# A sparse-attention stage cut into units of one key group instead of units that pair both key groups

## The chip, the cores and the metric

One core of one Trainium2 chip. The metric is the device time of one execution in microseconds (us); the time of a kernel is the median of its runs.

## What is computed

The reference is a first block of two layers (gated short convolution, memory attention, sliding-window attention with sinks, gated feed-forward), followed by a second block that combines native sparse attention and retention, all for 512 tokens of width 1024 in 32-bit floats. The change touches only the sparse attention of the second block. There are 8 query heads of width 64 in 2 groups of 4; the four heads of a group share one set of keys and values. Cut to what matters:

```python
# q: (512, 8, 64); kc/vc: 31 compressed keys per group; ks/vs, kw/vw: 512 keys per group
p_c = masked_softmax(einsum('qghd,cgd->qghc', q, kc) * scale, mask_c)
p_s = masked_softmax(q . ks * scale, causal)      # "selected" branch: all blocks here
p_w = masked_softmax(q . kw * scale, causal)      # "window" branch, 512 wide
g = sigmoid(gate)                                 # three gates per head
o = g[0] * (p_c @ vc) + g[1] * (p_s @ vs) + g[2] * (p_w @ vw)
```

With 512 tokens, 8 selection blocks and a window of 512, both long branches are plain causal attention.

## The kernel before, in words

The kernel is one straight program for each engine, ordered by hand and tied together by semaphores. The large products are done in *strips*: strip `n` (0 to 254) multiplies 128 output features with all 512 tokens. TensorE (PE) runs 24 matmuls for it, 8 rounds of three (L1670, L1671, L1672: high times high, high times low, low times high part), each with 512 moving columns. ScalarE (ACT, L653) and VectorE (DVE, L1034) split the weights of later strips into high and low parts meanwhile.

The sparse attention runs between and beside strips 187 to 203. It is cut into 16 *units*, `u` = 0 to 15. `ns_unit(u)` returns the query block `b = u // 4` (128 queries), a bit, the branch `br` (selected or window) and the number of keys, `(b + 1) * 128`. In the kernel before the bit is `jp`, a pair of heads: a unit holds heads `2*jp` and `2*jp + 1` of **both** groups. Queries and keys of group 0 lie on partitions 0 to 63, those of group 1 on partitions 64 to 127.

For every strip of this stage, TensorE's order is: the values of unit `u - 1` (`ns_values`, L2015, and L2021 for the compressed branch if `br` is 1), the transposes of heads 0 and 1 of unit `u` (`ns_turn`, L1993), the scores of unit `u + 1` (`ns_scores_of`), the transposes of heads 2 and 3 of unit `u`, and then the strip, with the transposes of the compressed probabilities (`cmp_turn`, L2003) after its first round if `br` is 1.

- `ns_scores_of` issues four matmuls with a contraction of 64 (L1979), alternating group 0 and group 1, into four banks of PSUM, and then four bf16 matmuls of the identity with the causal mask (L1982), which add the mask to the last 128 keys of each bank. They contract over all 128 partitions.
- `ns_values` issues, for each chunk of 128 keys, one matmul for each group (L2015), 64 output features and 256 columns (two heads of 128 queries); group 0 writes partitions 0 to 63 and group 1 partitions 64 to 127 of PSUM bank 1. L2021 does the same for the 31 compressed keys.

A 32-bit float matmul of the program appears in the trace as two instructions (two passes over the same columns).

Beside this, VectorE takes the maxima of the scores (L1429), ScalarE the exponentials with sums (L901), VectorE inverts the sums and multiplies them with the gates (L1436, L1441), VectorE scales heads 0 and 1 (L1444) and ScalarE heads 2 and 3 (L911), and both copy the transposed probabilities back to SBUF (L1453, L921). `cmp_normalise(g)` (L1413 to L1423) normalises the compressed probabilities of one group on VectorE; before, both groups are done one after the other at strip 188. The first unit, `u` = 0, has a special place at strip 188, in which TensorE waits for the gates, issues the scores of unit 1 and then waits for VectorE's probabilities of unit 0.

Of the kernel before, what the change touches and what calls it, by code (L numbers as in the profile page):

```python
# [26 lines left out]
ALU = mybir.AluOpType  # L27
AX = mybir.AxisListType

P = 128  # L30
# [4 lines left out]
HD = 64  # L35
# [47 lines left out]
NCMP = 31  # L83
CLEN = 32
CSTRIDE = 16
GH = 4
# [11 lines left out]
def build(nc, a, out):  # L98
# [27 lines left out]
    ident = sb("ident", [P, P])  # L126
# [10 lines left out]
    gate_n = sb("gate_n", [P, TB, 24])  # L137
# [259 lines left out]
    def ns_unit(u):  # L397


        return u // 4, u % 4 // 2, u % 2, (u // 4 + 1) * P  # L400
# [71 lines left out]
    with nc.Block() as block:  # L472
# [167 lines left out]
        def _(act):  # L640
# [252 lines left out]
            act.dma_start(rope_r[:], a["rope"][1]).then_inc(rope_in, 16)  # L893

            def ns_exps(u):
                b, jp, br, keys = ns_unit(u)
                act.wait_ge(ns_max, u + 1)
                if u >= 2:
                    act.wait_ge(ns_turned, GH * (u - 1))
                for j in range(GH):  # L900
                    act.activation(p_n[:, u % 2, j, 0:keys], ps[:, 2 + j, 0:keys], ACT.Exp,  # L901
                                   bias=nmx[:, u % 2, j:j + 1], accum_out=den[:, u % 2, j:j + 1])\
                        .then_inc(ns_exp, 1)
# [9 lines left out]

            def ns_evac(u, js):

                b, jp, br, keys = ns_unit(u)
                if u:
                    act.wait_ge(ns_pv, u)
                for j in js:
                    act.wait_ge(ns_turned, GH * u + j + 1)  # L920
                    act.activation(pT_n[:, 0:b + 1, j * P:(j + 1) * P],  # L921
                                   ps[:, 6 + j % 2, 0:keys].rearrange("p (c t) -> p c t", t=P), ACT.Copy)\
                        .then_inc(ns_pTa, 1)

            def ns_out(u):
                b, jp, br, keys = ns_unit(u)
                if jp and br:
# [100 lines left out]
        def _(dve):  # L1028
# [379 lines left out]

            def cmp_normalise(g):
                dve.wait_ge(cm_exp, g + 1)  # L1410
                if g:
                    dve.wait_ge(cm_probs, 5)
# [18 lines left out]

            def ns_normalise(u):

                b, jp, br, keys = ns_unit(u)
                dve.wait_ge(ns_exp, GH * u + GH)
                dve.reciprocal(den[:, u % 2, :], den[:, u % 2, :]).then_inc(ns_den, 1)  # L1436
                dve.wait_ge(ns_den, 2 * u + 1)
                dve.wait_ge(gate_ready, 1)
                gates = gate_n[:, b, :].rearrange("p (g j r) -> p g j r", g=2, j=GH)
                by_group = den[:, u % 2, :].rearrange("p (g j) -> p g j", g=2)  # L1440
                dve.tensor_tensor(by_group, by_group, gates[:, :, 2 * jp:2 * jp + 2, 1 + br], ALU.mult)\  # L1441
                    .then_inc(ns_den, 1)
                dve.wait_ge(ns_den, 2 * u + 2)
                dve.tensor_tensor(p_n[:, u % 2, 0:2, 0:keys], p_n[:, u % 2, 0:2, 0:keys],  # L1444
                                  den[:, u % 2, 0:2].unsqueeze(2).to_broadcast([P, 2, keys]), ALU.mult)\
                    .then_inc(ns_probs_d, 1)

            def ns_evac(u):
                b, jp, br, keys = ns_unit(u)
# [107 lines left out]
            for n in range(N_SECOND, N_END):  # L1557
# [85 lines left out]
        def _(pe):  # L1643
# [326 lines left out]
                    ins.then_inc(cm_scores, 1)  # L1970

            def ns_scores_of(u):
                b, jp, br, keys = ns_unit(u)
                if u:
                    pe.wait_ge(ns_exp, GH * u)
                for j in range(2):
                    for g in range(2):
                        r = slice(HD * g, HD * g + HD)
                        pe.matmul(ps[:, 2 + 2 * g + j, 0:keys], qn[r, 2 * jp + j, b * P:(b + 1) * P],  # L1979
                                  (ks, kw)[br][r, 0:keys], start=True, stop=False)  # L1980
                for k in range(GH):
                    ins = pe.matmul(ps[:, 2 + k, b * P:keys], ident_b, causal, start=False, stop=True)  # L1982
                ins.then_inc(ns_scores, 1)

            def ns_turn(u, js):

                b, jp, br, keys = ns_unit(u)
                pe.wait_ge(*((ns_probs_d, u + 1) if js[0] == 0 else (ns_probs_a, 2 * u + 2)))
                for j in js:
                    if j >= 2:  # L1990
# [4 lines left out]
                    ins.then_inc(ns_turned, 1)  # L1995

            def cmp_turn(u):
                b, jp, br, keys = ns_unit(u)
                pe.wait_ge(ns_pTa, 3 * u + 2)
                pe.wait_ge(cm_probs, 10)  # L2000
                for k in range(GH):
                    head = p_c[:, k // 2, b * GH + 2 * jp + k % 2, :]
                    ins = pe.transpose(ps[0:NCMP, 6, k * P:(k + 1) * P], head, ident[:])  # L2003
                ins.then_inc(cm_turned, 1)

            def ns_values(u):
                b, jp, br, keys = ns_unit(u)
                pe.wait_ge(ns_pTd, u + 1)
                pe.wait_ge(ns_pTa, 3 * u + 3)
                if jp == 0 and br == 0:  # L2010
# [12 lines left out]
                ins.then_inc(ns_pv, 1)  # L2023

            def ret_scores(h):
# [302 lines left out]
```

## Time and profile before

| what | value |
|---|---|
| runs of the kernel before | 1748.61, 1750.02, 1765.98 us |
| median | 1750.02 us |
| time of the profiled execution | 1765.98 us |
| its span, first to last instruction | 1764.2 us |
| mean granted clock of TensorE | 0.982 |
| TensorE matmul busy | 1713.4 us, 97% of the span |
| VectorE, ScalarE, GpSimd busy | 866.1, 574.6, 156.6 us |

The profiled execution is the slowest of the three. A granted clock of 1.00 is TensorE's 2.4 GHz, 0.50 is 1.2 GHz. In the timeline the first column is the start in us from the span's start, the second the length of the row from its first start to its last end, then engine, line, operation, output and inputs, shapes and the count of instructions that the row merges. Matmuls are pipelined, so an instruction's length holds more than its share of the engine: the distance from a row's start to the next row's start is what it takes.

### The profile page before, as it was taken

What the parts mean: (1) busy time and instruction counts of PE and PEld (TensorE: products, weight loads), DVE (VectorE), ACT (ScalarE), POOL (GpSimd) and SP (SyncE); (2) the same over time, 40 slices, a digit from 0 to 9 for tenths busy, and PEclk for the clock granted to TensorE, in tenths of its full rate; (3) what the DMA queues carried; (4) which work ended last, traced back from release to release, by engine and by line L of the source; (5) the groups of instructions that cost most, each with busy time, mean ns of one, the idle gap of its engine ahead of it and who ended that gap; (6) DMA issues with size and microseconds to landing.
All of it is one profiled execution on the core that took longest, in us unless ns stands there. A gap on an engine that the chain in (4) does not pass through costs nothing.

```text
span 1764.2 us, 20811 instructions
## 1 busy us (share of the span) xinstructions
PE 1713.4 (97%) x7846; PEld 1348.0 (76%) x7846; DVE 866.1 (49%) x1089; ACT 574.6 (33%) x964; POOL 156.6 (9%) x146
## 2 busy tenths in 40 slices
PE   7999999999999999999999999999999999999996
PEld 6877888888888775587888888878676777778884
DVE  5665544444433455554444433353476656345433
ACT  5322332222222334533332223220245541233231
POOL 3100200000000001220000001122211001000001
PEclk9999999999999998999999999997999999999997
DMA  5322623333322311022322332251111111232221
GB/s 206 120 72 84 146 86 97 99 100 100 115 82 84 119 60 36 1 96 88 100 98 95 104 115 94 68 194 36 48 61 48 49 60 35 74 107 95 96 84 48
DMA packets 43902, 154.47 MB, mean 88 GB/s; under 512 B 5149, under 2 KB 8894, under 8 KB 43326
## 3 DMA queue, kind: packets, MB, share of 16 engines
q1 hardware_dynamic: 39874, 146.49, 24.9%
q10 hardware_dynamic: 3964, 7.11, 1.8%
q8 instruction: 43, 0.70, 0.2%
q14 instruction: 21, 0.17, 0.0%
HBM read 149.13 MB, written 4.45 MB: 87 GB/s over the span
## 4 chain that ended last, share of the span: by engine, by line
PE 79%; issue 15%; DVE 3%; ACT 1%; POOL 1%; DMA 0%; SPq 0%; ACTq 0%; POOLq 0%; DVEq 0%
PE ps L1670 22%; PE ps L1672 22%; PE ps L1671 22%; PE ps L1857 1%; PE ps L1828 1%; PE ps L1993 1%; PE ps L1979 1%; PE ps L2015 1%; PE ps L1935 1%; PE ps L1699 1%; POOL acc L561 1%; PE ps L1719 1%; PE ps L2039 1%; PE ps L1843 1%; DVE w_lo L1034 0%
## 5 line engine op out<-in xcount | busy, mean ns | idle before, releaser
L1670 PE MATMUL ps<-a_hi,w_hi 128*128 128x512 f32 (+1 forms) x1368 | 549.6, 402 | 13.3 <-DVE a_lo L1039 8.6
L1671 PE MATMUL ps<-a_lo,w_hi 128*128 128x512 f32 (+1 forms) x1368 | 536.1, 392 | 0.0
L1672 PE MATMUL ps<-a_hi,w_lo 128*128 128x512 f32 (+1 forms) x1368 | 535.7, 392 | 0.0
L1034 DVE TENSOR_TENSOR w_lo<-raw,w_hi 128x1024 fp32r<-128x1024 f32 (+1 forms) x254 | 322.6, 1270 | 271.6 <-ACT w_hi L653 266.6
L653 ACT ACTIVATE w_hi<-raw 128x1024 fp32r<-128x1024 f32 (+1 forms) x254 | 272.5, 1073 | 259.1 <-PE ps L1672 259.1
L1670 PEld LDWEIGHTS ps<-a_hi,w_hi 128*128 128x128 f32 (+1 forms) x1368 | 257.8, 188 | 78.6 <-issue 17.4
L1672 PEld LDWEIGHTS ps<-a_hi,w_lo 128*128 128x128 f32 (+1 forms) x1368 | 257.9, 189 | 56.0
L1671 PEld LDWEIGHTS ps<-a_lo,w_hi 128*128 128x128 f32 (+1 forms) x1368 | 258.1, 189 | 52.2 <-issue 2.2
L1060 DVE TENSOR_TENSOR tmp<-ps,rstd 128x512 f32<-128x512 f32 x121 | 83.4, 691 | 164.3 <-PE ps L1672 154.2
L1670 PE MATMUL ps<-g_hi,w_hi 128*128 128x512 f32 x352 | 138.7, 394 | 0.0
L1671 PE MATMUL ps<-g_lo,w_hi 128*128 128x512 f32 x352 | 138.7, 394 | 0.0
L1672 PE MATMUL ps<-g_hi,w_lo 128*128 128x512 f32 x352 | 138.7, 394 | 0.0
L561 POOL TENSOR_TENSOR acc<-acc,sq 128x512 f32<-128x512 f32 (+1 forms) x40 | 50.5, 1264 | 572.8 <-ACT sq L662 571.0
L800 ACT ACTIVATE g_hi<-tmp 128x512 f32 (+1 forms) x44 | 27.8, 632 | 199.7 <-DVE tmp L1228 199.7
L662 ACT ACTIVATE sq<-x 128x512 f32<-128x512 f32 (+1 forms) x40 | 25.1, 631 | 179.4 <-DVE x L1073 173.9
L1671 PEld LDWEIGHTS ps<-g_lo,w_hi 128*128 128x128 f32 x352 | 65.8, 187 | 16.5
L1670 PEld LDWEIGHTS ps<-g_hi,w_hi 128*128 128x128 f32 x352 | 65.8, 187 | 16.2
L1672 PEld LDWEIGHTS ps<-g_hi,w_lo 128*128 128x128 f32 x352 | 65.8, 187 | 16.2
L1039 DVE SCALAR_TENSOR_TENSOR a_lo<-x,gains,a_hi 128x512 fp32r<-128x512 f32 (+1 forms) x40 | 47.7, 1202 | 52.6 <-ACT a_hi L665 52.6
L1073 DVE TENSOR_TENSOR x<-x,ps 128x512 f32<-128x512 f32 (+1 forms) x32 | 22.0, 688 | 100.6 <-PE ps L1672 100.6
L796 ACT ACTIVATE tmp<-tmp 128x512 f32<-128x512 f32 x44 | 27.8, 632 | 123.9 <-DVE tmp L1060 123.9
L1670 PE MATMUL ps<-y_hi,w_hi 128*128 128x512 f32 x128 | 50.8, 397 | 1.0 <-DVE u_s L1060 1.0
(257 smaller groups left out, 1870.4 us busy)
## 6 DMA issues: line engine op xcount, KB each, us to landing
raw<-w SPq DMA_DIRECT2D x143, 512.0 KB, 3.5
raw<-w8b SPq DMA_DIRECT2D x70, 512.0 KB, 3.5
raw<-w_down SPq DMA_DIRECT2D x32, 704.0 KB, 4.0
w<-cmp_w SPq DMA_DIRECT2D x2, 2048.0 KB, 10.8
rel_scratch<-table ACTq DMA_DIRECT2D x1, 2298.0 KB
raw<-w_nsa_o SPq DMA_DIRECT2D x8, 256.0 KB, 2.6
out<-x SPq DMA_DIRECT2D x8, 256.0 KB, 2.0
bias<-rel_scratch ACTq DMA_DIRECT2D x1, 1536.0 KB, 8.6
```

Of the source, the lines that this page charges most:

```text
L561: pool.tensor_tensor(acc[:, 0:cols], acc[:, 0:cols], sq[:, k % 2, 0:cols], ALU.add).then_inc(acc_ready, 1)
L653: act.activation(w_hi[:, slot, 0:w], raw[:, raw_slot, 0:w], ACT.Copy)\
L662: act.activation(sq[:, slot, 0:cols], src, ACT.Square).then_inc(sq_ready, 1)
L796: act.activation(tmp[:, 2 * j, :], tmp[:, 2 * j, :], ACT.Silu).then_inc(silu_ready, 1)
L800: act.activation(g_hi[:, m, :], tmp[:, 2 * j + 1, :], ACT.Copy).then_inc(g_hi_ready, 1)
L1034: dve.tensor_tensor(w_lo[:, slot, 0:w], raw[:, raw_slot, 0:w], w_hi[:, slot, 0:w].bitcast(F32), ALU.subtract).then_inc(w_lo_ready, 1)
L1039: dve.scalar_tensor_tensor(a_lo[:, k, :], x[:, k, :], gains[:, g, bass.ds(k, 1)], a_hi[:, k, :].bitcast(F32), ALU.mult, ALU.subtract)\
L1060: ins = dve.tensor_tensor(dst, ps[:, bank, :], rstd[:], ALU.mult)
L1073: dve.tensor_tensor(x[:, k, :], x[:, k, :], ps[:, bank, :], ALU.add).then_inc(lin_read, 1)
L1670: pe.matmul(o, wh, hi[:, k0 + k, 0:cols], start=start and at == 0, stop=False)
L1671: pe.matmul(o, wh, lo[:, k0 + k, 0:cols], start=False, stop=False)
L1672: ins = pe.matmul(o, wl, hi[:, k0 + k, 0:cols], start=False, stop=stop and at == kt - 1)
```

## The change

The second number that `ns_unit` returns (itself not changed: 0 or 1) is now read as the group `g`. A unit holds all four heads of **one** group and one branch.

```diff
             def ns_scores_of(u):
-                b, jp, br, keys = ns_unit(u)
+                b, g, br, keys = ns_unit(u)
+                r = slice(HD * g, HD * g + HD)
                 if u:
                     pe.wait_ge(ns_exp, GH * u)
-                for j in range(2):
-                    for g in range(2):
-                        r = slice(HD * g, HD * g + HD)
-                        pe.matmul(ps[:, 2 + 2 * g + j, 0:keys], qn[r, 2 * jp + j, b * P:(b + 1) * P],
-                                  (ks, kw)[br][r, 0:keys], start=True, stop=False)
-                for k in range(GH):
-                    ins = pe.matmul(ps[:, 2 + k, b * P:keys], ident_b, causal, start=False, stop=True)
+                for j in range(GH):
+                    pe.matmul(ps[:, 2 + j, 0:keys], qn[r, j, b * P:(b + 1) * P], (ks, kw)[br][r, 0:keys],
+                              start=True, stop=False)
+                    ins = pe.matmul(ps[:, 2 + j, b * P:keys], ident_b, causal, start=False, stop=True)
                 ins.then_inc(ns_scores, 1)
...
             def cmp_turn(u):
-                pe.wait_ge(cm_probs, 10)
-                for k in range(GH):
-                    head = p_c[:, k // 2, b * GH + 2 * jp + k % 2, :]
-                    ins = pe.transpose(ps[0:NCMP, 6, k * P:(k + 1) * P], head, ident[:])
+                pe.wait_ge(cm_probs, 5 * (g + 1))
+                for j in range(GH):
+                    ins = pe.transpose(ps[0:NCMP, 6, j * P:(j + 1) * P], p_c[:, g, b * GH + j, :], ident[:])
                 ins.then_inc(cm_turned, 1)
...
             def ns_values(u):
-                heads = slice(2 * jp * P, 2 * (jp + 1) * P)
+                o = ps[HD * g:HD * g + HD, 1, :]
                 for c in range(b + 1):
-                    for g in range(2):
-                        ins = pe.matmul(ps[HD * g:HD * g + HD, 1, heads], (vs, vw)[br][:, c, g * HD:(g + 1) * HD],
-                                        pT_n[:, c, 2 * g * P:2 * (g + 1) * P],
-                                        start=(br == 0 and c == 0), stop=False)
+                    ins = pe.matmul(o, (vs, vw)[br][:, c, g * HD:(g + 1) * HD], pT_n[:, c, :],
+                                    start=(br == 0 and c == 0), stop=False)
                 if br:
                     pe.wait_ge(cm_pT, u // 2 + 1)
-                    for g in range(2):
-                        ins = pe.matmul(ps[HD * g:HD * g + HD, 1, heads], vc[:, g, :],
-                                        pT_c[:, 2 * g * P:2 * (g + 1) * P], start=False, stop=True)
+                    ins = pe.matmul(o, vc[:, g, :], pT_c[:], start=False, stop=True)
                 ins.then_inc(ns_pv, 1)
```

On VectorE the gates are read as one strided slice of four, and the second `cmp_normalise` comes one strip later:

```diff
             def ns_normalise(u):
-                gates = gate_n[:, b, :].rearrange("p (g j r) -> p g j r", g=2, j=GH)
-                by_group = den[:, u % 2, :].rearrange("p (g j) -> p g j", g=2)
-                dve.tensor_tensor(by_group, by_group, gates[:, :, 2 * jp:2 * jp + 2, 1 + br], ALU.mult)\
-                    .then_inc(ns_den, 1)
+                dve.tensor_tensor(den[:, u % 2, :], den[:, u % 2, :],
+                                  gate_n[:, b, 12 * g + 1 + br:12 * g + 12:3], ALU.mult).then_inc(ns_den, 1)
...
-                if n == NS_FIRST + 1:
-                    cmp_normalise(0)
-                    cmp_normalise(1)
+                if NS_FIRST < n <= NS_FIRST + 2:
+                    cmp_normalise(n - 1 - NS_FIRST)
```

How this moves the instructions. TensorE before, around the values of unit 13, the transposes of unit 14 and the scores of unit 15 (512 keys; `vw` and `kw` are values and keys of the window branch, `pT_n` the transposed probabilities, `qn` the queries):

```order
2884 L2015 MATMUL ps<-pT_n,vw 64x256 x8
2885 L2021 MATMUL ps<-pT_c,vc 64x256 x2
2886 L1993 MATMUL ps<-ident,p_n 128x128 x8
2887 L1979 MATMUL ps<-kw,qn 128x512 x4
2888 L1982 MATMUL ps<-masks 128x128 x4
2889 L1993 MATMUL ps<-ident,p_n 128x128 x8
2890 L1670 MATMUL ps<-a_hi,w_hi 128x512
```

The same place in the changed kernel (L2006 and L2010 are the values, L1986 the transposes, L1973 the scores, L1975 the masks, L1665 the strip):

```order
2974 L2006 MATMUL ps<-pT_n,vw 64x512 x4
2975 L2010 MATMUL ps<-pT_c,vc 64x512
2976 L1986 MATMUL ps<-ident,p_n 128x128 x8
2977 L1973 MATMUL ps<-kw,qn 128x512
2978 L1975 MATMUL ps<-masks 128x128
2979 L1973 MATMUL ps<-kw,qn 128x512
2980 L1975 MATMUL ps<-masks 128x128
2981 L1973 MATMUL ps<-kw,qn 128x512
2982 L1975 MATMUL ps<-masks 128x128
2983 L1973 MATMUL ps<-kw,qn 128x512
2984 L1975 MATMUL ps<-masks 128x128
2985 L1986 MATMUL ps<-ident,p_n 128x128 x8
```

The value matmuls became half as many and twice as wide, all to one half of the output partitions; the score matmuls stayed as many and as wide, all on one half of the partitions, and a mask matmul now stands behind each of them instead of four behind all.

VectorE before, strips 188 and 189, from the first operation of `cmp_normalise(0)` (`d_80` the sums of the compressed probabilities `p_c`, `den` the sums of the units):

```order
514 L1413 TENSOR_REDUCE d_80<-p_c 128x16
515 L1415 TENSOR_SCALAR d_80<-d_80 128x16
516 L1417 RECIPROCAL d_80<-d_80 128x16
517 L1421 TENSOR_TENSOR d_80<-d_80,gate_n 128x16
518 L1423 TENSOR_TENSOR p_c<-p_c,d_80 128x496
519 L1413 TENSOR_REDUCE d_80<-p_c 128x16
520 L1415 TENSOR_SCALAR d_80<-d_80 128x16
521 L1417 RECIPROCAL d_80<-d_80 128x16
522 L1421 TENSOR_TENSOR d_80<-d_80,gate_n 128x16
523 L1423 TENSOR_TENSOR p_c<-p_c,d_80 128x496
524 L1436 RECIPROCAL den<-den 128x4
```

The changed kernel has the second run of five here, just ahead of the sums of unit 2 (L1411 is the reduction, L1434 the reciprocal of `den`):

```order
528 L1368 TENSOR_TENSOR rot_r<-t_122,rope_r 64x512
529 L1411 TENSOR_REDUCE d_80<-p_c 128x16
530 L1413 TENSOR_SCALAR d_80<-d_80 128x16
531 L1415 RECIPROCAL d_80<-d_80 128x16
532 L1419 TENSOR_TENSOR d_80<-d_80,gate_n 128x16
533 L1421 TENSOR_TENSOR p_c<-p_c,d_80 128x496
534 L1434 RECIPROCAL den<-den 128x4
```

Five small operations moved from ahead of unit 1's normalisation to ahead of unit 2's. ScalarE, GpSimd and the DMA queues keep their order.

## Rows read from the trace of the kernel before

**Rows 1.** The page: busy time, share of the span, instructions.
```profile
PE 1713.4 (97%) x7846; PEld 1348.0 (76%) x7846; DVE 866.1 (49%) x1089; ACT 574.6 (33%) x964; POOL 156.6 (9%) x146
```

**Rows 2.** TensorE's waits from 1252 to 1436 us: total, times, longest.
```profile
PE ps L1993 <- DVE p_n L1444: 1.5, 2, 1.3
PE ps L1993 <- DVE pT_n L1453: 1.1, 2, 0.9
```

**Rows 3.** Windows: length, busy time of each engine, granted clock, DMA share, GB/s.
```profile
1190.00:1220.00 30.00, 28.39 (x112) 23.98 (x112) 14.18 (x21) 2.33 (x3) 6.18 (x4) 0.60 0.12 36
...
1271.50:1275.00 3.50, 3.23 (x10) 2.42 (x11) 2.30 (x4) 1.70 (x5) 1.28 (x1) 0.51 0.00 0
1275.00:1436.00 161.00, 159.89 (x951) 114.02 (x950) 107.31 (x146) 84.51 (x216) 19.16 (x15) 1.00 0.16 51
```

**Rows 4.** Timeline of TensorE: scores of unit 14, 512 keys.
```profile
1402.46 1.99 PE L1979 MATMUL ps<-ks,qn 64*128 64x512 f32 x8
...
1403.00 1.02 PE L1979 MATMUL ps<-ks,qn 64*128 64x512 f32 x4
...
1403.86 0.59 PE L1979 MATMUL ps<-ks,qn 64*128 64x512 f32 x2
...
1404.38 0.40 PE L1982 MATMUL ps<-masks 128*128 128x128 bf16 x4
```

**Rows 5.** Timeline of TensorE: scores of a unit with 256 keys.
```profile
1296.93 1.14 PE L1979 MATMUL ps<-ks,qn 64*128 64x256 f32 x8
1298.00 0.40 PE L1982 MATMUL ps<-masks 128*128 128x128 bf16 x4
```

**Rows 6.** Timeline of TensorE: scores of one head group in the first block.
```profile
673.15 1.56 PE L1828 MATMUL ps<-kT,qT 64*128 64x256 f32 x6
674.64 0.86 PE L1857 MATMUL ps<-pT_sw,vn 128*64 128x384 f32 x2
```

**Rows 7.** Timeline of TensorE: values of unit 1 (one chunk), then unit 13 (four chunks).
```profile
1287.77 0.65 PE L2015 MATMUL ps<-pT_n,vw 128*64 128x256 f32 x4
1288.35 0.65 PE L2021 MATMUL ps<-pT_c,vc 31*64 31x256 f32 x4
...
1411.52 1.95 PE L2015 MATMUL ps<-pT_n,vw 128*64 128x256 f32 x16
1413.39 0.65 PE L2021 MATMUL ps<-pT_c,vc 31*64 31x256 f32 x4
1413.97 0.44 PE L1993 MATMUL ps<-ident,p_n 128*128 128x128 f32 x2
```

**Rows 8.** Timeline of TensorE: from a full-width strip to 64-row matmuls and back.
```profile
1258.58 0.39 PE L1671 MATMUL ps<-a_lo,w_hi 128*128 128x512 f32 x1
1258.81 0.40 PE L1672 MATMUL ps<-a_hi,w_lo 128*128 128x512 f32 x1
1259.13 0.63 PE L1966 MATMUL ps<-kc,qn 64*128 64x31 f32 x4
```

**Rows 9.** Timeline of TensorE: scores of unit 1, probabilities of units 0 and 1.
```profile
1269.18 0.71 PE L1979 MATMUL ps<-kw,qn 64*128 64x128 f32 x8 [0.35 <-DVE gate_n L1564]
...
1271.51 0.66 PE L1993 MATMUL ps<-ident,p_n 128*128 128x128 f32 x2 [1.29 <-DVE p_n L1444]
...
1280.29 0.44 PE L1993 MATMUL ps<-ident,p_n 128*128 128x128 f32 x2 [0.25 <-DVE p_n L1444]
```

**Rows 10.** Timeline of VectorE: `cmp_normalise(1)` and what follows it.
```profile
1277.40 0.67 DVE L1413 TENSOR_REDUCE d<-p_c 128x16 f32<-128x496 f32 x1
...
1279.40 0.17 DVE L1436 RECIPROCAL den<-den 128x4 f32<-128x4 f32 x1
```

**Rows 11.** Timeline of VectorE: maxima and probabilities of unit 14.
```profile
1405.35 2.28 DVE L1429 TENSOR_REDUCE nmx<-ps 128x4 f32<-128x2048 f32 x1
...
1411.07 2.27 DVE L1444 TENSOR_TENSOR p_n<-p_n,den 128x1024 f32<-128x1024 f32 x1
```

More of the change, by code:

```diff
@@ L914, in ns_evac @@
             def ns_evac(u, js):
-                b, jp, br, keys = ns_unit(u)
+                b, g, br, keys = ns_unit(u)
                 if u:
@@ L925, in ns_out @@
             def ns_out(u):
-                b, jp, br, keys = ns_unit(u)
-                if jp and br:
+                b, g, br, keys = ns_unit(u)
+                if g and br:
                     act.wait_ge(ns_pv, u + 1)
@@ L1410, in cmp_normalise @@
                 dve.wait_ge(cm_exp, g + 1)
-                if g:
-                    dve.wait_ge(cm_probs, 5)
                 dve.tensor_reduce(d16[:], p_c[:, g], AX.X, ALU.add).then_inc(cm_probs, 1)
@@ L1432, in ns_normalise @@
             def ns_normalise(u):
-                b, jp, br, keys = ns_unit(u)
+                b, g, br, keys = ns_unit(u)
                 dve.wait_ge(ns_exp, GH * u + GH)
@@ L1448, in ns_evac @@
             def ns_evac(u):
-                b, jp, br, keys = ns_unit(u)
+                b, g, br, keys = ns_unit(u)
                 if u:
@@ L1972, in ns_scores_of @@
             def ns_scores_of(u):
-                b, jp, br, keys = ns_unit(u)
+                b, g, br, keys = ns_unit(u)
+                r = slice(HD * g, HD * g + HD)
                 if u:
                     pe.wait_ge(ns_exp, GH * u)
-                for j in range(2):
-                    for g in range(2):
-                        r = slice(HD * g, HD * g + HD)
-                        pe.matmul(ps[:, 2 + 2 * g + j, 0:keys], qn[r, 2 * jp + j, b * P:(b + 1) * P],
-                                  (ks, kw)[br][r, 0:keys], start=True, stop=False)
-                for k in range(GH):
-                    ins = pe.matmul(ps[:, 2 + k, b * P:keys], ident_b, causal, start=False, stop=True)
+                for j in range(GH):
+                    pe.matmul(ps[:, 2 + j, 0:keys], qn[r, j, b * P:(b + 1) * P], (ks, kw)[br][r, 0:keys],
+                              start=True, stop=False)
+                    ins = pe.matmul(ps[:, 2 + j, b * P:keys], ident_b, causal, start=False, stop=True)
                 ins.then_inc(ns_scores, 1)
             def ns_turn(u, js):
-                b, jp, br, keys = ns_unit(u)
+                b, g, br, keys = ns_unit(u)
                 pe.wait_ge(*((ns_probs_d, u + 1) if js[0] == 0 else (ns_probs_a, 2 * u + 2)))
@@ L1997, in cmp_turn @@
             def cmp_turn(u):
-                b, jp, br, keys = ns_unit(u)
+                b, g, br, keys = ns_unit(u)
                 pe.wait_ge(ns_pTa, 3 * u + 2)
-                pe.wait_ge(cm_probs, 10)
-                for k in range(GH):
-                    head = p_c[:, k // 2, b * GH + 2 * jp + k % 2, :]
-                    ins = pe.transpose(ps[0:NCMP, 6, k * P:(k + 1) * P], head, ident[:])
+                pe.wait_ge(cm_probs, 5 * (g + 1))
+                for j in range(GH):
+                    ins = pe.transpose(ps[0:NCMP, 6, j * P:(j + 1) * P], p_c[:, g, b * GH + j, :], ident[:])
                 ins.then_inc(cm_turned, 1)
             def ns_values(u):
-                b, jp, br, keys = ns_unit(u)
+                b, g, br, keys = ns_unit(u)
                 pe.wait_ge(ns_pTd, u + 1)
                 pe.wait_ge(ns_pTa, 3 * u + 3)
-                if jp == 0 and br == 0:
+                if g == 0 and br == 0:
                     pe.wait_ge(oa_ready, b) if b else pe.wait_ge(cmp_ready, 2)
-                heads = slice(2 * jp * P, 2 * (jp + 1) * P)
+                o = ps[HD * g:HD * g + HD, 1, :]
                 for c in range(b + 1):
-                    for g in range(2):
-                        ins = pe.matmul(ps[HD * g:HD * g + HD, 1, heads], (vs, vw)[br][:, c, g * HD:(g + 1) * HD],
-                                        pT_n[:, c, 2 * g * P:2 * (g + 1) * P],
-                                        start=(br == 0 and c == 0), stop=False)
+                    ins = pe.matmul(o, (vs, vw)[br][:, c, g * HD:(g + 1) * HD], pT_n[:, c, :],
+                                    start=(br == 0 and c == 0), stop=False)
                 if br:
                     pe.wait_ge(cm_pT, u // 2 + 1)
-                    for g in range(2):
-                        ins = pe.matmul(ps[HD * g:HD * g + HD, 1, heads], vc[:, g, :],
-                                        pT_c[:, 2 * g * P:2 * (g + 1) * P], start=False, stop=True)
+                    ins = pe.matmul(o, vc[:, g, :], pT_c[:], start=False, stop=True)
                 ins.then_inc(ns_pv, 1)
```

## The prediction

> **What bounds the kernel now.** I read the page first: TensorE is busy for 97% of the span, the next engine, VectorE, for 49% [rows 1]. The share is an average, so I read the stage that the change touches by its windows and its waits. From 1275 to 1436 us TensorE is busy for 159.9 of 161 us at full clock, VectorE for 107.3, ScalarE for 84.5 [rows 3]. TensorE's waits for VectorE's probabilities (L1444) and copies (L1453) in the stage come to 1.5 + 1.1 = 2.6 us [rows 2]. So here nearly every microsecond that TensorE gets or loses is one of the kernel's time, and what the other engines gain or lose counts only if TensorE comes to wait. After that I read TensorE's timeline block by block, always from the start of a row to the start of the next, since an instruction's own length is modelled and overlaps its neighbours.
>
> **Scores: the pairs.** In a unit with 512 keys the eight instructions of L1979 start at 1402.46 and the masks at 1404.38: 1.92 us [rows 4]. The last two start at 1403.86, and between 1403.00 and 1403.86 four start; so they go two by two, one wave of two each 0.43 us. 512 columns in two passes for four heads would be eight times 0.43 if each ran alone; four waves mean that the instruction on partitions 0 to 63 and the one on 64 to 127 share their time. The same at 256 keys: eight instructions in 1298.00 - 1296.93 = 1.07 us [rows 5]. The counterexample stands in the first block, where all heads of a unit lie in one half of the partitions: six instructions of the same shape take 674.64 - 673.15 = 1.49 us [rows 6]. Take off 0.21 us for the start and the end of a block (1.92 - 4 x 0.427) and each of those six costs 0.213 us; eight paired ones cost (1.07 - 0.21) / 8 = 0.108 each. Pairing is worth a factor of two, and after the change all four heads of a unit lie in one half. Each unit then has eight waves for four: 4 x 0.213 x 2 = 1.71 us more at 512 keys, 0.427 us for each 128 keys. Four units of each width: 4 x 0.427 x (1 + 2 + 3 + 4) = **17.1 us**.
>
> **Scores: the masks between them.** Going from full-height matmuls to 64-row ones and back costs something each time. Into them: L1672 to L1966 is 1259.13 - 1258.81 = 0.32 us where the step before was 0.23 [rows 8], so 0.09. The first wave there lasts 1403.00 - 1402.46 = 0.54 instead of 0.43, so its weights were not loaded ahead: 0.11. Out again: 1404.38 - 1403.86 = 0.52 instead of 0.43, so 0.09 [rows 4]. Together 0.29 us a round trip. Before, a unit makes one round trip, since the four masks stand together; now it makes four, since each mask (128 rows high) stands between two score matmuls (64 rows). That is three more in each of 16 units, 48 x 0.29 = **13.9 us**. No row shows single masks in alternation, so this is the least certain term: its ends are 0 (all hidden) and 48 x 0.40 = 19 us (if the mask's own weights, shown at no cost so far, came out at another 0.11). I take 0.29, as each part of it is in a row.
>
> At this place two rules of the Trainium skill are at odds. The rows show the 0.09 us gaps and the 0.11 us of exposed weights [rows 4, 8]. "TensorEngine Tiling (Array Packing)", Key Properties, says that changing the tiling mode, not just the tile, drains the engine; "TensorE: Matmul & The Clock Gate", The mechanism (packing small matmuls), says that weight loads are pulled ahead of running matmuls when they go to other row groups or into the background buffer. By the first the term stands as above; by the second it is near zero, which is the first rival below. The trace agrees with the first.
>
> **Values.** Unit 1 has one chunk of 128 keys: L2015 takes 1288.35 - 1287.77 = 0.58 us. Unit 13 has four: 1413.39 - 1411.52 = 1.87 us [rows 7]. A further chunk costs (1.87 - 0.58) / 3 = 0.43 us for four instructions of 256 columns, which is two waves of 0.215. After, a chunk is two instructions of 512 columns, both on the same half: 0.86 us. So 0.43 more for each chunk, and there are 4 x (1 + 2 + 3 + 4) = 40 chunks: **17.2 us**. The compressed values (1413.97 - 1413.39 = 0.58, one chunk) go the same way: 8 x 0.43 = **3.4 us**. Half as many instructions save nothing that can be seen: 0.215 us a wave is the columns and 2 ns.
>
> **VectorE and ScalarE.** The operations on probabilities, maxima and copies keep their number and shape, and the gates are the same four numbers per row. I cost them at nothing; the cover is TensorE's work, 161 us against 107 [rows 3]. Would a wait replace it? The tightest place is unit 14: maxima from 1405.35 (2.28 us), probabilities of heads 0 and 1 done at 1411.07 + 2.27 = 1413.34 [rows 11], read by the transposes at 1413.97 [rows 7]: 0.6 us of slack. After, the scores end 1.71 + 0.87 = 2.6 us later relative to the step's start, so this chain moves by at most 2.6; but TensorE reaches the transposes 2.6 + 1.7 (values) later, with the compressed values 4.7. The slack grows.
>
> **The moved `cmp_normalise(1)`.** It took VectorE 1279.40 - 1277.40 = 2.0 us [rows 10] ahead of unit 1's probabilities, for which TensorE waited 0.25 us at 1280.29 [rows 9]. Now it stands ahead of unit 2's. What is queued behind it there are the sums and probabilities of unit 2 and TensorE's transposes of them; TensorE comes to these 1.30 (scores) + 0.43 + 0.43 (both values of unit 1) = 2.2 us later than before, which covers the 2.0. I take 0, with ends 0 and 1 us. It gives back the 0.25 us, which the wider values of unit 0 (0.43) would fill anyway: **-0.3**.
>
> **What is hidden in a wait.** In the first step TensorE issues unit 1's scores at 1269.18 and then waits 1.29 us for unit 0's probabilities [rows 9]. Those scores grow by 0.43 + 3 x 0.29 = 1.30 us, all inside the wait: **-1.3**. After that idle time the granted clock was 0.51 in the mean from 1271.5 to 1275.0 [rows 3], nearly all at 1.2 GHz. With the wait filled, this should not happen. It can give back up to half of 3.4 us; since part of it went in a small wait, I take **-1.3** (ends 0 and -1.7).
>
> **The sum.** 17.1 + 13.9 + 17.2 + 3.4 = 51.6; less 0.3, 1.3 and 1.3 makes **+48.7 us**. The profiled execution took 1765.98 us (a span of 1764.2 and 1.8 around it), so its like would take 1814.7. But it is the slowest of three, 16 us above the median; some 12 us of that may be the stretch from 1190 to 1220 us at a mean clock of 0.60 (about 24 us at half speed) [rows 3], which lies ahead of the change. On the median of 1750.02 the forecast is **1798.7 us**, 2.8% more.
>
> **The rivals.**
> - *The alternation is hidden.* Weights are loaded under the running matmul also across the change of height. Then the 13.9 fall away, the first wait is filled by 0.43 only and the half clock stays: 37.7 - 0.7 = +37.0, 1787. For it: columns of 0.43 us are long enough to hide any weights. Against it: the gap of 0.09 us stands at every such change of the stage. 12%.
> - *The clock falls.* TensorE now has 48 more short gaps and half of the array's rows idle in the scores. One more stretch like that from 1190 to 1220 us costs some 12 us: 1811. For it: that stretch was not idle either (28.4 of 30 us busy). Against it: from 1275 to 1436 the clock was 1.00 with 16 such round trips in it. 10%.
> - *A new wait in each step.* If VectorE or ScalarE come late after all, by 1 us in each of 16 steps: 1815. Against it is the slack above. 5%.
> - *Not slower: the pairs never shared the array.* If two instructions on two halves are only issued together and stream one after the other, a lone group loses nothing. Then both pair terms are zero and only the round trips stay: 13.9 less the 1.3 + 0.3 + 1.3 is +11, 1761, within what can be told from no change. It decides from the point where a paired wave of 256 columns takes 0.43 us; [rows 5, 6] give 0.21. 1%.
>
> **How the numbers follow.** The forecast itself, 1792 to 1806, has 72%. Its neighbours at 1787 and 1811 to 1815 are reached by a range of 1784 to 1813. A change under about 1% (17.5 us) can't be told from none in this kernel; slower by more than that is all but the last rival and some unnamed mishap: slower 0.97, within 1% 0.02, faster 0.01.
>
> **What would show it right or wrong.** In the profile after: scores of a 512-key unit start about 4.8 us before the transposes that follow (2.16 before, masks included); each mask matmul starts some 0.52 us after the start of the second pass before it and the next score matmul about 0.15 us after the mask; a chunk of values costs 0.86 us; TensorE's wait of 1.3 us in the first step is gone, and with it the half clock at 1271 us. The stage should be about 49 us longer and everything ahead of it unchanged. I am wrong if the score block has the length of eight waves and no more (3.9 us with the masks), or if TensorE shows waits of over 3 us for VectorE or ScalarE there.

## The result: 2.7% slower, and the profile after

The changed kernel takes 1813.58 us in the median of its first four runs (1799.85, 1799.94, 1827.21, 1829.09), the kernel before 1754.08 beside it. Four further runs took 1800.38, 1805.95, 1812.87 and 1827.25 us. The ratio is 1.0274, with a 95% interval of 1.0212 to 1.0337. One thing must be known to read these: an execution can hold long stretches with TensorE's granted clock at half, the runs near 1828 us do, and the ratio leaves them out. The forecast was 1798.7 us with a range of 1784 to 1813. It meets the two fastest of the first four to 1.3 us; the median of the four, halfway between two near 1800 and two near 1828, lies half a microsecond above the range.

The profiled execution took 1829.09 us and has two such stretches: 28 us ahead of the change, in the place where the kernel before has its own in [rows 3], and 34 us at the start of the stage. The first as a window, columns as in [rows 3]; the second stands below:

```profile
1191.00:1219.00 28.00, 28.00 (x104) 23.62 (x104) 12.08 (x17) 1.22 (x2) 6.15 (x4) 0.51 0.12 38
```

Half of 28 and half of 34 is 31 us. In a later profile of the same kernel, at 1803.0 us, the first is missing and the second is 6.8 us long; the difference between them, 14 + 13.6, is the distance between 1800 and 1828 us.

The page's busy times of the changed kernel, to compare with [rows 1]:

```profile
PE 1778.8 (97%) x7750; PEld 1367.3 (75%) x7750; DVE 867.2 (47%) x1089; ACT 575.0 (31%) x964; POOL 156.6 (9%) x146
```

TensorE has 96 instructions less (40 chunks and 8 compressed blocks, each with two instructions for four) and is busy for 65 us longer. Some 15 of these are the clock's ((34.1 - 3.4) / 2, the stretch at the start of the stage here and in [rows 3]). VectorE and ScalarE are as busy as before. So nothing was added; the same work came to cost more on one engine.

The windows of the changed kernel, first the slow stretch, then from the first values to the last; the same second stretch of the kernel before follows in a fence of its own. Columns as in [rows 3]:

```profile
1256.30:1290.40 34.10, 33.49 (x97) 22.44 (x96) 9.75 (x19) 8.35 (x25) 2.99 (x2) 0.50 0.06 18
1294.12:1496.72 202.60, 202.09 (x822) 116.68 (x821) 104.83 (x136) 80.29 (x203) 19.18 (x15) 1.00 0.12 38
```
```profile
1279.38:1433.40 154.02, 152.91 (x918) 108.43 (x917) 102.62 (x135) 80.62 (x205) 19.16 (x15) 1.00 0.16 50
```

From the values of unit 0 to those of unit 15, all at full clock in both, the change costs 202.6 - 154.0 = 48.6 us. This is the figure to hold the forecast's terms against. The window leaves out the scores of units 0 and 1, so they come to 16.2 (pairs) + 12.2 (42 round trips of 0.29) + 20.6 (values) - 0.3 (the short wait) = 48.7 us. VectorE's busy time differs by 2 us, and TensorE is idle for half a microsecond in 202: no wait came in place of anything.

TensorE's timeline of the changed kernel, scores of unit 15 with 512 keys (L1973 scores, L1975 masks), beside [rows 4]:

```profile
1472.13 1.12 PE L1973 MATMUL ps<-kw,qn 64*128 64x512 f32 x2
1473.18 0.23 PE L1975 MATMUL ps<-masks 128*128 128x128 bf16 x1
1473.34 1.12 PE L1973 MATMUL ps<-kw,qn 64*128 64x512 f32 x2
...
1476.83 0.23 PE L1975 MATMUL ps<-masks 128*128 128x128 bf16 x1
1476.89 1.04 PE L1986 MATMUL ps<-ident,p_n 128*128 128x128 f32 x8
```

One head takes 1.05 us and its mask 0.16, four times: 1476.89 - 1472.13 = 4.76 us where it was 2.16. Two waves alone are 0.85; the other 0.2 are the exposed weights (0.11) and the gap on the way out to the mask (0.09), as in the forecast, and 0.09 of the mask's 0.16 is the gap on the way back in.

The values of unit 14 in the changed kernel, four chunks, beside [rows 7]:

```profile
1483.34 3.65 PE L2006 MATMUL ps<-pT_n,vs 128*64 128x512 f32 x8
1486.92 0.44 PE L1986 MATMUL ps<-ident,p_n 128*128 128x128 f32 x2
```

3.58 us for 1.87, and half the instructions. The compressed values of unit 13:

```profile
1470.11 1.07 PE L2010 MATMUL ps<-pT_c,vc 31*64 31x512 f32 x2
1471.11 1.09 PE L1986 MATMUL ps<-ident,p_n 128*128 128x128 f32 x8
```

1.00 us for 0.58. TensorE's waits from 1240 to 1500 us in the changed kernel are these (compare [rows 2]); the wait of 1.3 us for the probabilities (L1444 before) is gone:

```profile
PE ps L1986 <- DVE pT_n L1449: 0.8, 2, 0.5
PE ps L1973 <- DVE gate_n L1560: 0.3, 1, 0.3
PE ps L1973 <- DVE tmp L1510: 0.2, 1, 0.2
```

### The profile page after: what moved, and what is told of

The parts are those of the page before. It is cut to its first block, busy times and chain, and to the rows that moved or that the text cites. A ratio compares the mean times of both kernels' runs of the same rounds, so it can differ in the third digit from the quotient of the medians.

```text
span 1827.4 us, 20618 instructions
## 1 busy us (share of the span) xinstructions
PE 1778.8 (97%) x7750; PEld 1367.3 (75%) x7750; DVE 867.2 (47%) x1089; ACT 575.0 (31%) x964; POOL 156.6 (9%) x146
## 4 chain that ended last, share of the span: by engine, by line
PE 80%; issue 15%; DVE 2%; POOL 1%; ACT 1%; DMA 0%; SPq 0%; ACTq 0%; POOLq 0%; DVEq 0%
PE ps L1665 22%; PE ps L1666 21%; PE ps L1667 21%; PE ps L1973 3%; PE ps L2006 2%; PE ps L1852 1%; PE ps L1823 1%; PE ps L1986 1%; PE ps L1930 1%; PE ps L1694 1%; POOL acc L561 1%; PE ps L1714 1%; PE ps L2027 1%; PE ps L1961 1%; PE ps L1838 1%
## 5 line engine op out<-in xcount | busy, mean ns | idle before, releaser
L1665 PE MATMUL ps<-a_hi,w_hi 128*128 128x512 f32 (+1 forms) x1368 | 554.1, 405 | 12.9 <-DVE a_lo L1039 8.3
L1665 PEld LDWEIGHTS ps<-a_hi,w_hi 128*128 128x128 f32 (+1 forms) x1368 | 260.0, 190 | 79.2 <-issue 17.7
L1665 PE MATMUL ps<-g_hi,w_hi 128*128 128x512 f32 x352 | 138.7, 394 | 0.0
L1665 PEld LDWEIGHTS ps<-g_hi,w_hi 128*128 128x128 f32 x352 | 65.8, 187 | 16.3
L1665 PE MATMUL ps<-y_hi,w_hi 128*128 128x512 f32 x128 | 50.8, 397 | 1.0 <-DVE u_s L1060 1.0
```

The lines of the kernel that those rows point to most:

```text
L1665: pe.matmul(o, wh, hi[:, k0 + k, 0:cols], start=start and at == 0, stop=False)
```

## The experiments

### The masks behind all scores again

```diff
                 for j in range(GH):
                     pe.matmul(ps[:, 2 + j, 0:keys], qn[r, j, ...], (ks, kw)[br][r, 0:keys], ...)
+                for j in range(GH):
                     ins = pe.matmul(ps[:, 2 + j, b * P:keys], ident_b, causal, start=False, stop=True)
```

> The changed kernel with its four mask matmuls behind the four score matmuls again; units still hold one group. The theory of the forecast: 48 round trips of 0.29 us go, so the score block of a 512-key unit is 8 x 0.427 + 0.21 = 3.6 us and with its masks 3.85 us instead of 4.77, and 0.9 us less for each unit; about 13 us less than the changed kernel, 35 us more than the kernel before. The rival (weights are loaded under the running matmul across the change of height, and the 0.3 us that stand behind each score pair in the changed kernel belong to something that stays): no change against the changed kernel, 49 us more than before.

Measured: 1788.5 us median (1785.2 to 1789.8), 1.0191 of the kernel before (1.0124 to 1.0258), that is some 12 us under the changed kernel's 1800. Its timeline, scores of a 512-key unit:

```profile
1417.14 3.70 PE L1973 MATMUL ps<-ks,qn 64*128 64x512 f32 x8
1420.77 0.40 PE L1976 MATMUL ps<-masks 128*128 128x128 bf16 x4
1421.00 1.05 PE L1987 MATMUL ps<-ident,p_n 128*128 128x128 f32 x8
```

3.86 us with masks. From the first values to the last it takes 189.99 us (the window below), 12.6 less than the changed kernel, for 14 units with three round trips less each: 12.6 / 42 = 0.30 us a round trip. The forecast had 0.29; the rival that hides it falls.

```profile
1267.21:1457.20 189.99, 189.48 (x823) 117.48 (x822) 104.29 (x136) 80.21 (x203) 19.16 (x15) 1.00 0.12 41
```

### The pairs kept, a mask behind each score

```diff
                 for j in range(2):
                     for g in range(2):
-                        r = slice(HD * g, HD * g + HD)
-                        pe.matmul(ps[:, 2 + 2 * g + j, 0:keys], ...)
-                for k in range(GH):
-                    ins = pe.matmul(ps[:, 2 + k, b * P:keys], ident_b, causal, start=False, stop=True)
+                        r, k = slice(HD * g, HD * g + HD), 2 * g + j
+                        pe.matmul(ps[:, 2 + k, 0:keys], ...)
+                        ins = pe.matmul(ps[:, 2 + k, b * P:keys], ident_b, causal, start=False, stop=True)
```

> The kernel before, pairs of both groups kept in the order of issue, but each score matmul followed at once by its mask matmul. The theory of the forecast: a full-height matmul between the two of a pair keeps them from sharing the array, so both score terms come back without the value term: a 512-key score block with masks takes 4.8 us as in the changed kernel, and the kernel takes 17.1 + 13.9 less what the wait in the first step hides (1.3 to 2.6), so +28 to +30 us. The rival (masks only add their round trips and the pairs still overlap): +13.9 less the wait, +12 us.

Measured: 1782.5 us median, 1.0162 (1.0076 to 1.0248); three of four runs at 1780.5 to 1784.3, the fourth at 1807.9. Its timeline has the changed kernel's pattern though both groups are in the unit:

```profile
1413.42 1.12 PE L1979 MATMUL ps<-ks,qn 64*128 64x512 f32 x2
1414.47 0.23 PE L1981 MATMUL ps<-masks 128*128 128x128 bf16 x1
1414.63 1.12 PE L1979 MATMUL ps<-ks,qn 64*128 64x512 f32 x2
```

The stage is 182.97 us, 28.95 more than before, against 16.2 (pairs of units 2 to 15) + 12.6 (42 round trips) = 28.8. A full-height matmul between two halves ends their sharing, so the masks alone bring back the whole score term even with both groups in the unit. What the changed kernel has beyond this one is the values: 202.6 - 183.0 = 19.6 us, or 20.3 us without TensorE's idle time (0.5 and 1.2 us of the two windows), where the forecast's values came to 20.6.

### Only the order of the values and of the scores

In these the pairs are all there, but the instructions of one half come first. Values by whole group:

```diff
-                for c in range(b + 1):
-                    for g in range(2):
+                for g in range(2):
+                    for c in range(b + 1):
                         ins = pe.matmul(ps[HD * g:HD * g + HD, 1, heads], ...)
```

> The kernel before with the values issued for all chunks of group 0 and then for all chunks of group 1; same instructions, other order. If the two halves of the array only overlap for instructions that stand next to each other (in-order start, the theory behind the forecast), a unit of four chunks has 15 waves of 0.215 us for 8: its L2015 block takes 3.4 us instead of 1.87, and the kernel takes 13.8 us more (0.215 x (1 + 3 + 5 + 7) x 4). If each half takes its instructions from a queue of its own that looks far enough ahead, the block stays at 1.87 us and the time does not change.

Measured: 1756.8 us, 1.0019 (0.9986 to 1.0053). The four-chunk block takes 2.79 us, neither the 3.4 nor the 1.87 of the two theories; three chunks take 1.93 for 1.45; one and two chunks are unchanged at 0.58 and 1.02. Four blocks of each length make (0.92 + 0.48) x 4 = 5.6 us, which lies within the interval. Windows of 0.9 us from the start of a four-chunk block, L2015 alone, with the count of instructions that touch each (an instruction over the edge counts in both); this kernel:

```profile
1387.30:1388.20 0.90, 0.88 (x4) 1.00 0.00 0
1388.20:1389.10 0.90, 0.90 (x9) 1.00 0.00 0
1389.10:1390.00 0.90, 0.90 (x7) 1.00 0.00 0
```

and the kernel before:

```profile
1411.50:1412.40 0.90, 0.88 (x8) 1.00 0.00 0
1412.40:1413.30 0.90, 0.90 (x10) 1.00 0.00 0
```

In the first 0.9 us four instructions start instead of eight: group 0 runs alone, and then both run. The second half of the array begins when four of the eight instructions of the first are behind, so that four are still ahead of it in the program. The same rule gives the three chunks: 2 of 6 alone, 4 together, 2 alone are 8 x 0.215 + 0.21 = 1.93 us. The scores by group:

```diff
-                for j in range(2):
-                    for g in range(2):
+                for g in range(2):
+                    for j in range(2):
                         r = slice(HD * g, HD * g + HD)
```

> The kernel before with the scores issued as both heads of group 0, then both heads of group 1, masks behind them as before. In-order start: seven waves for four, a 512-key block of 1.92 + 3 x 0.43 = 3.2 us, and the kernel 0.107 x 3 x (1 + 2 + 3 + 4) x 4 = 12.8 us longer. A queue for each half: the block stays at 1.92 us and the time does not change.

Measured: 1751.9 us, 0.9988 (0.9955 to 1.0021). The block does not change (1407.01 - 1405.08 = 1.93), as here only four instructions of group 0 stand ahead:

```profile
1405.08 1.99 PE L1979 MATMUL ps<-ks,qn 64*128 64x512 f32 x8
1407.01 0.40 PE L1982 MATMUL ps<-masks 128*128 128x128 bf16 x4
```

Values in blocks of two chunks (four instructions) for each group, to test the reach of four:

```diff
-                for c in range(b + 1):
-                    for g in range(2):
+                for c0 in range(0, b + 1, 2):
+                    for g in range(2):
+                        for c in range(c0, min(c0 + 2, b + 1)):
```

> The kernel before with the values in blocks of two chunks: group 0, group 0, group 1, group 1. With values by whole group the second half of the array began when the fifth instruction of the first half did. If the reach is four instructions, this order costs nothing: the four-chunk block stays at 1.87 to 1.9 us. If instead any run of one group costs its share, it takes 2.3 us or more and the kernel is some 3 us longer.

Measured: 1757.1 us median (1748.95 to 1766.44), 1.0000 of the kernel before (0.9963 to 1.0037); the four-chunk block is 1396.18 - 1394.25 = 1.93 us, the three-chunk block 1.45 as before.

```profile
1394.25 2.00 PE L2016 MATMUL ps<-pT_n,vs 128*64 128x256 f32 x16
1396.18 0.44 PE L1993 MATMUL ps<-ident,p_n 128*128 128x128 f32 x2
```

So the pairs need not be neighbours. Neither theory of the first two expectations fits both runs; what the three runs fit is a reach of about four instructions (two matmuls of the program): a half that has work within that distance starts it. Whether the limit counts instructions, matmuls or something that goes with them was not varied. Where a unit holds only one group, as in the changed kernel, there is nothing to find at any distance.

### Both normalisations at strip 188

```diff
...
+                if g:
+                    dve.wait_ge(cm_probs, 5)
...
-                if NS_FIRST < n <= NS_FIRST + 2:
-                    cmp_normalise(n - 1 - NS_FIRST)
+                if n == NS_FIRST + 1:
+                    cmp_normalise(0)
+                    cmp_normalise(1)
```

> The changed kernel with both cmp_normalise calls back at strip 188. The theory of the forecast: the moved operations cost and gain nothing that is seen, since the wait they could shorten (0.25 us at the probabilities of unit 1) is filled by the wider values of unit 0; within 0.3 us of the changed kernel in the stage. The rival (the move is worth its 2.0 us on the path): TensorE waits at unit 1's transposes for 1 to 2 us more than in the changed kernel.

Measured: 1813.3 us median of four (1803.42 to 1832.44), 1.0300 (1.0241 to 1.0358), not to be told from the changed kernel on the same chip (1.0291, below). The question stays open. The profiled execution shows no wait at unit 1's transposes, but most of its strip 188 ran at half clock (7.3 us long instead of 5.6), which hides VectorE's work, and so did the strip in the changed kernel's own profile. What full clock shows in the kernel before comes from the version with the values by group. Up to this place it is the kernel before (unit 0 has one chunk), and it had no slow stretch there:

```profile
1264.13 0.65 PE L2015 MATMUL ps<-pT_n,vs 128*64 128x256 f32 x4
1266.12 0.44 PE L1993 MATMUL ps<-ident,p_n 128*128 128x128 f32 x2 [1.33 <-DVE p_n L1444]
```

There TensorE waits 1.33 us, not 0.25 as in [rows 9]. So at full clock there is a wait that the move could shorten; what it is worth in the changed kernel was not measured.

### The clock

The forecast let a wait of 1.3 us go and the half clock behind it with it. The changed kernel again, and the changed kernel with the masks of unit 0 alone in one piece:

```diff
                 for j in range(GH):
                     pe.matmul(ps[:, 2 + j, 0:keys], ...)
-                    ins = pe.matmul(... causal ...)
+                    if u:
+                        ins = pe.matmul(... causal ...)
+                for j in range(0 if u else GH):
+                    ins = pe.matmul(... causal ...)
```

> The changed kernel itself again, as the standard beside the others on the same chip. By the forecast its executions without the long stretch at half clock take 1750 + 48.7 = 1799 us; a third or so of them near 1827 us, as when it was first timed, if the stretch comes by chance from one execution to the next.

> The changed kernel, but unit 0 alone has its four masks behind its four score matmuls. By the round trips this is worth 3 x 0.29 = 0.9 us. It tests the clock: if the alternation of unit 0, just ahead of the strips with the compressed scores, is what makes the granted clock fall for over 30 us in some executions of the changed kernel (34 us at half in the profiled one), these executions of about 1827 us disappear; if not, about a third of the runs are still there.

> The changed kernel with the masks of unit 0 alone in one piece, again, for the clock. None of its six runs had the long stretch at half clock (about 1827 us). If it has it in any run now, the alternation of unit 0 is not what it takes.

Measured: the changed kernel 1803.5 us median (1801.95 to 1818.93), 1.0291 (1.0242 to 1.0341); the other 1801.2 and again 1807.2 us (1799.99 to 1818.46 in twelve runs). None of these eighteen runs is near 1828 us. But that takes both stretches of the first profile, and a run of 1814 to 1819 us, of which there are six, can have either. The one of them that was profiled (1814.19 us, masks of unit 0 in one piece) has the stretch ahead of the stage, and at its start only 3.4 us at half, as the kernel before has in [rows 3]:

```profile
1190.00:1220.00 30.00, 30.00 (x110) 25.22 (x110) 11.44 (x16) 1.22 (x2) 6.15 (x4) 0.55 0.11 36
1271.50:1275.00 3.50, 3.41 (x9) 2.79 (x10) 2.48 (x4) 1.90 (x8) 1.18 (x1) 0.51 0.07 8
```

The version with both normalisations at strip 188 ran on the same chip as the changed kernel again, and its profiled execution (1832.44 us) has both stretches, the second 34 us long. Twelve runs without a time near 1828 us prove nothing about unit 0, and the cause of the stretch stays open. In the profile of the changed kernel again, windows of the first step of the stage, its slow part and the rest:

```profile
1256.25:1267.80 11.55, 11.29 (x41) 8.21 (x41) 7.30 (x18) 4.96 (x17) 1.28 (x1) 0.70 0.14 45
1257.30:1264.10 6.80, 6.54 (x21) 4.71 (x21) 4.81 (x12) 3.35 (x13) 1.28 (x1) 0.50 0.07 19
1267.80:1470.43 202.63, 202.12 (x822) 116.72 (x821) 104.78 (x136) 80.21 (x203) 19.16 (x15) 1.00 0.11 38
```

The wait of 1.3 us is gone here and the clock is at half for 6.8 us all the same, twice as long as in [rows 3]. What stood ahead of it was a wait of 0.35 us for the gates and the first two heads of unit 1 with their changes of height. From unit 1's scores to unit 0's values the step takes 11.55 us, and took 1279.38 - 1269.18 = 10.20 before: 1.35 us more, where I had forecast 1.3 less. In the profile with only 3.4 us at half it takes 1278.97 - 1268.45 = 10.52 us, 0.3 more than before. The last row repeats the 202.6 us of the first profile, to 0.03 us.

Nor is the idle gap enough. The kernel with the values by group has the wait of 1.29 us in this step, as [rows 9], and no stretch at half:

```profile
1255.21 0.71 PE L1979 MATMUL ps<-kw,qn 64*128 64x128 f32 x8 [0.35 <-DVE gate_n L1564]
...
1257.54 0.41 PE L1993 MATMUL ps<-ident,p_n 128*128 128x128 f32 x2 [1.29 <-DVE p_n L1444]
```
```profile
1240.00:1280.00 40.00, 36.43 (x209) 26.34 (x209) 26.10 (x49) 18.14 (x56) 5.68 (x5) 1.00 0.15 46
```

It also shows what the full clock gives back there in the kernel before. Its step takes 1264.13 - 1255.21 = 8.92 us instead of 10.20, but then comes the wait of 1.33 us for unit 1's probabilities instead of 0.25: 10.25 against 10.45 us together. The wait for VectorE takes back most of what the full clock gives.

### The round trip elsewhere, and a version that beats both

Before, the compressed scores (L1966) go four instructions at a time between the rounds of strips 186 and 187: 16 round trips of the same kind. In one piece for each group:

```diff
             def cmp_scores(g, at):
-                if at == 0:
+                if at < KT - 1:
+                    return
+                if at == KT - 1:
...
-                for k in range(16 * at // KT, 16 * (at + 1) // KT):
+                for k in range(16):
```

> The kernel before with the 16 compressed score matmuls of a group issued in one piece after the last round of their strip instead of two after each of eight rounds. This prices the change of array height in another place and may beat both kernels. If a round trip costs about 0.29 us there too, 14 of them go: 4 us less than before, a round of three strip matmuls in between at 0.69 us instead of 0.81 to 0.90. If only the masks' alternation is dear (the round trip is not what costs): no change.

> The version with the compressed scores of a group in one piece again, beside the paired one. Its stage was 4 us shorter in the profile at equal clock, its time 0.16% less with an interval that reached 0. Expected: 1746 to 1748 us where the kernel before takes 1750 to 1753.

Measured: 1747.5 us, 0.9984 (0.9950 to 1.0017), and again 1747.2 us, 0.9963 (0.9927 to 1.0000): at the edge of what the times can tell. The traces tell it. From the start of strip 186 to the scores of unit 1, before and in this version:

```profile
1243.07:1269.18 26.11, 25.55 (x134) 15.62 (x132) 8.39 (x14) 7.21 (x14) 4.68 (x3) 1.00 0.12 41
```
```profile
1230.66:1252.53 21.87, 21.52 (x135) 15.66 (x133) 8.50 (x14) 7.22 (x14) 4.75 (x3) 0.99 0.15 49
```

4.24 us less for 14 round trips is 0.30 us each, a third measurement and in another place. And both groups in one piece after strip 186, in two banks (it also waits for the last reader of bank 1, and VectorE takes the second group's maxima from there):

```diff
+                for g in range(2):
+                    pe.matmul(ps[:, (7, 1)[g], 0:16 * NCMP], ident_b, mask_c, start=True, stop=False)
+                for k in range(16):
+                    for g in range(2):
+                        ins = pe.matmul(ps[:, (7, 1)[g], k * NCMP:(k + 1) * NCMP], ...)
...
-                           N_GATE: lambda k: cmp_scores(0, k),
-                           N_RET: lambda k: cmp_scores(1, k)}
+                           N_GATE: cmp_scores}
```

> A version meant to beat both kernels: the kernel before with the compressed scores of both groups in one piece after strip 186, alternating group 0 and group 1 and writing two banks (7 and 1), so that strip 187 is free of them. Round trips saved: 15 of 16, 4 us, as in the version with one piece for each group. If the weight loads of the two halves overlap as well as their matmuls (these have 31 columns, so the 0.11 us a matmul takes alone is its weights), the 64 instructions take half of 64 x 0.112 us, another 3.6 us: 7.7 us less than before in the stage. If weights load one after the other, only the 4 us. What could take it back: VectorE and ScalarE late for unit 0 in the shorter strip 187.

Measured: 1743.9 us against 1751.9 beside it, 0.9952 (0.9918 to 0.9985): half a per cent faster than the kernel before, and so faster than both. The same stretch takes 19.74 us with 3.4 us of it at half clock, so 18.0 at full clock, 8.1 less than before where 7.7 were expected:

```profile
1229.05:1248.79 19.74, 19.39 (x134) 12.90 (x132) 8.58 (x14) 7.21 (x14) 4.74 (x3) 0.91 0.17 54
```

One group in one piece, in the first of the two versions, takes

```profile
1248.07 3.75 PE L1968 MATMUL ps<-kc,qn 64*128 64x31 f32 x32
1251.75 0.42 PE L2108 MATMUL ps<-ident,tmp 24*128 24x24 f32 x4
```

3.68 us for 32 instructions; both groups in the second take

```profile
1235.50 3.76 PE L1965 MATMUL ps<-kc,qn 64*128 64x31 f32 x64
1239.09 0.49 PE L1978 MATMUL ps<-ks,qn 64*128 64x128 f32 x2
```

3.59 us for 64. On one half an instruction takes 0.115 us, though its 31 columns would take 0.03 by the 0.215 us of 256; the rows of the weight loads are as long as the blocks:

```profile
1248.07 3.64 PEld L1968 LDWEIGHTS ps<-kc,qn 64*128 64x128 f32 x32 [0.22 <-issue]
```
```profile
1235.50 3.65 PEld L1965 LDWEIGHTS ps<-kc,qn 64*128 64x128 f32 x64 [0.41 <-issue]
```

Twice as many loads in the same time: the weight loads of two halves overlap too. This agrees with the Trainium skill, "TensorEngine Tiling (Array Packing)", Key Properties: different tiles can load weights and multiply in parallel.

## Why the prediction was right, and where it missed

- **What bounds.** Held. TensorE was idle for 0.5 us of the 202.6, and no other engine took its place.
- **Pairs in the scores, 17.1 us.** Held. A 512-key block without masks between grew by 3.63 - 1.92 = 1.71 us in the first experiment, as worked out.
- **Masks between, 13.9 us.** Held: 0.30 us a round trip where the rows had given 0.29, in three experiments. The rival in which the alternation is hidden was 13 us off. By the rule of the Trainium skill, "TensorEngine Tiling (Array Packing)", Key Properties, that a change of tiling mode drains the engine, the term had to stand; the traces agree, at 0.30 us.
- **Values, 17.2 + 3.4 us.** Held for the size (1.71 us for four chunks, 1.00 - 0.58 = 0.42 for the compressed ones, 20.3 in all against the kernel with the masks between). The forecast spoke of pairs that go two by two; that they stand side by side in the program is not a condition, within four instructions.
- **The wait in the first step, -1.3 us.** Held: filled by unit 1's scores.
- **The half clock behind it, -1.3 us.** This step failed. With the gap filled the stretch was 3.4, 6.8 or 34 us instead of none, and with 6.8 the step cost 1.35 us more. I had tied the fall of the clock to the one idle gap that stood before it. It also falls with that gap filled, and with the gap there it need not fall. The stretch of 34 us is the rival "the clock falls" come true; I had priced it at 12 us, and against 6.8 us it costs 13.6. Whether it came for the reasons given there is not shown. (Of the sixteen round trips that I held against that rival, fourteen lie in its window; the scores of units 0 and 1 come before 1275 us.)
- **The moved normalisation, 0 and -0.3.** No wait stands at unit 1's transposes in the changed kernel, as forecast, but all its profiles had a slow stretch in that step; at full clock the question is open.

The sum of the stage in an execution without the long stretch is 1.3 (unit 0's scores) + 1.35 + 48.6 = 51.3 us, or 50.2 with 3.4 us at half, where 48.7 were forecast; the difference is the clock's. That the forecast of 1798.7 meets 1799.9 so closely is thus in part luck: the changed kernel again took 1803.5 us, 50.4 more than the kernel before beside it.

## What to carry to other kernels

Matmuls that use half of the array's rows or columns cost the same alone or with a partner on the other half, so look in the profile for blocks in which twice the instructions fit into the time, and keep work for both halves within a few instructions of each other; whoever regroups heads should pair across the halves and not within one. Bunch what changes the height of the array: each excursion cost 0.3 us in the three places measured, however small the matmul in it. And a term that rests on the clock rising again needs more behind it than the removal of one gap.

## What the runs showed that I had not expected

- A half of the array starts work that stands up to four instructions behind the other half's in the program: 1.93 us for a four-chunk block in blocks of four, 1.87 in strict alternation, 2.79 with eight of one half ahead.
- Weight loads on two halves overlap as well as the matmuls: 64 small instructions in 3.59 us, 32 on one half in 3.68.
- TensorE's clock was at half for 3.4, 6.8 or 34 us at the start of the stage in kernels whose order there hardly differs, in one without any idle gap over 0.4 us ahead of it. In another, with an idle gap of 1.29 us, it did not fall.
